# One load per expert matrix instead of two, with the gate and up columns read in groups of four

## The chip, the cores and the metric

The kernel runs on one core of one Trainium2 chip. The metric is the device time of one execution in microseconds (us); three executions of the kernel before took 1219.07 us in the median (1218.62 to 1219.9).

## What is computed

One decoder layer for 256 tokens of width 1024, all in float32. After pooling, attention and a first layer norm comes a mixture of experts: each token goes to 4 of 32 experts, and each expert has three matrices of 1024 x 1024. Cut to what matters:

```python
u2 = layer_norm(x) * (1.0 + scale2) + shift2
logits = u2 @ w_router + b_router              # top 4 of 32, softmax
# for the tokens xb that chose expert e:
g = xb @ w_gate[e] + b_gate[e]
up = xb @ w_up[e] + b_up[e]
g = minimum(g, 7.0); up = clip(up, -7.0, 7.0)
h = g * sigmoid(1.702 * g) * (up + 1.0)
y = h @ w_down[e] + b_down[e]                  # times the router's weight, added to the token's row
x = layer_norm(DN_ALPHA * x + (1.0 + gate2) * moe(u2), ln2_g, ln2_b)
```

The expert matrices are 32 x 3 x 4.19 MB = 402.65 MB and are read once each.

## The kernel before

Every engine has its own hand-written program, with semaphores between them. The first part (`w_ada`, `w_in`, attention, `w_o`) streams its weights through the first six of eight slots of 2 MB in on-chip memory, the `ring`; the last two slots hold attention data. The expert loop then has all eight slots. TensorE is PE in the profile, VectorE DVE, ScalarE ACT, and SyncE (SP) issues the loads.

An expert matrix is loaded as two units of 2 MB (`expert_view`, `expert_source`, L255 to L268). Unit `k` of a matrix is 512 of its rows; partition `p` gets four consecutive rows, which is one run of 16 KB in HBM and one in the slot. The units go in the order gate, up, down, expert after expert. Units 0 to 7 go into the ring as its slots come free (L407 to L413). Units 8 and 9, the up matrix of expert 1, go into four buffers that are free by then (`extra_tiles`, L418 to L425). Every later unit waits on `pe_unit_used`, the count of units that PE has finished, until the unit eight places before it in the ring is used (L428 to L441). The waiting instruction stands in SP's program order, so what is behind it waits too.

PE's loop for an expert (`turn`) does this in order:

- gate: 16 matmuls from two units. The stationary operand is `x_sel` (128 rows of the contraction x 64 selected tokens), the moving operand is a 512-wide half of a row of the weight tile. The lower 64 partitions of the PSUM bank take output columns 0 to 511, the upper 64 take 512 to 1023 (`stream`, L1246). Then 2 bias matmuls (L1258).
- two transposes of the scatter matrix (L1243)
- up: the same from two units, with its bias
- `gather` for the next expert (L1228 to L1237): 48 small bfloat16 matmuls. The stationary operand is 128 columns of `u2_parts`, picked by `feature_cols(k)` with a step of 4, since partition `p` of weight tile `k` holds row `4p + k` of the half.
- four transposes of the hidden tile `h` (L1271, operand also with a step of 4, float32), and `combine` of the previous expert (L1277)
- down: 16 matmuls from two units, after `h_t` is back from ACT

PE waits for each unit's own semaphore before its 8 matmuls (`unit_landed`). There are 32 experts in 8 turns of 4. A branch for experts with more than 64 tokens stands behind the loop and is not taken with these inputs.

Of the kernel before, what the change touches and what calls it, by code (L numbers as in the profile page):

```python
# [16 lines left out]
P = 128  # L17
D = 1024
# [48 lines left out]
RING = [6, 7, 2, 3, 4, 5, 0, 1]  # L67

# [51 lines left out]
def layer_kernel(nc, x, c, positions, w_ada, b_ada, w_in, pool_w, pool_scale, w_pool_out, w_attn_out, w_o,  # L120
# [3 lines left out]
    with ctx:  # L124
# [136 lines left out]
        def expert_view(m):  # L261
            return slot(RING[m % SLOTS]).rearrange("p (k n) -> p k n", k=4)

# [3 lines left out]
        extra_tiles = [[ln_rows[:, 0, :], ln_rows[:, 1, :], x_tok[:, 0, :], x_tok[:, 1, :]],  # L267
                       [late_rows[:, 0, :], late_rows[:, 1, :], late_rows[:, 2, :], ln_tok[:, D:2 * D]]]  # L268

        def expert_source(expert, k):  # L270
            rows = expert_rows[k // 2][bass.ds(expert * D + HALF * (k % 2), HALF), :]
            return rows.rearrange("(p k) n -> p k n", k=4)

        def feature_cols(k):
            return slice(HALF * (k // 4) + k % 4, HALF * (k // 4 + 1), 4)
# [105 lines left out]
        @block.sync  # L381
        def _(sp):
            for t in range(NT):
                sp.dma_start(x_tok[:, t, :], x[0, t * P:(t + 1) * P, :]).then_inc(ld_x[t], 16)
            sp.wait_ge(raw_cleared, 1)
            for m in range(3):
                sp.dma_start(b_ada_raw[32 * m:32 * m + 12, :],
                             b_ada[0].rearrange("(j n) -> j n", j=12)).then_inc(ld_b_ada, 16)

            def wait_used(u):  # L390
                if u[0] == "ada" and u[1] < 4:
                    sp.wait_ge(acc_read, u[1] + 1)
                elif u[0] == "ada":
                    sp.wait_ge(acc_ready, u[1] + 1)
                elif u[0] == "in":
                    sp.wait_ge(job_done, max(n for n, (v, _) in enumerate(jobs) if v == u) + 1)
                elif u[0] == "o":
                    sp.wait_ge(mix_done, 2 * NT)
                else:
                    sp.wait_ge(branch_done, KT // 2)  # L400

            for n, u in enumerate(FRONT):
                if n >= FRONT_SLOTS:
                    wait_used(FRONT[n - FRONT_SLOTS])
                sp.dma_start(unit_view(u), unit_source(u)).then_inc(slot_landed[n % FRONT_SLOTS], 16)  # L405
            last_in_slot = {n % FRONT_SLOTS: u for n, u in enumerate(FRONT)}
            for m in range(SLOTS):  # L407
                if RING[m] < FRONT_SLOTS:
                    wait_used(last_in_slot[RING[m]])
                else:  # L410
                    sp.wait_ge(attn_done, 1)
                sp.dma_start(expert_view(m), expert_source(m // UNITS, m % UNITS)) \
                  .then_inc(slot_landed[RING[m]], 16)  # L413

            def source(m):
                return expert_source(m // UNITS, m % UNITS)

            sp.wait_ge(u2_ready, 2 * NT)  # L418
            sp.dma_start(ln_rows, source(SLOTS)[:, 0:2, :]).then_inc(extra_landed[0], 16)
            sp.wait_ge(gate2_ready, 1)  # L420
            sp.dma_start(late_rows, source(SLOTS + 1)[:, 0:3, :]).then_inc(extra_landed[1], 16)
            sp.wait_ge(part_ready, 3 * NT)
            sp.dma_start(ln_tok[:, D:2 * D], source(SLOTS + 1)[:, 3, :]).then_inc(extra_landed[1], 16)
            sp.wait_ge(seeded, 2 * NT)
            sp.dma_start(x_tok[:, :, :], source(SLOTS)[:, 2:4, :]).then_inc(extra_landed[0], 16)  # L425


            for m in range(SLOTS + EXTRA, BODY * UNITS):  # L428
                before = m - EXTRA - SLOTS
                if before == SLOTS:  # L430
                    sp.wait_ge(pe_unit_used, SLOTS + 1)
                    for r, w in enumerate((ln2_g, ln2_b)):
                        sp.dma_start(ln_rows[:, r, :], w.to_broadcast([P, D])).then_inc(ld_ln2, 16)
                sp.wait_ge(pe_unit_used, before + 1 if before < SLOTS else before + EXTRA + 1)
                sp.dma_start(expert_view(m - EXTRA), source(m)) \
                  .then_inc(slot_landed[RING[(m - EXTRA) % SLOTS]], 16)
            with sp.Fori(1, TURNS) as i:
                for n in range(BODY * UNITS):
                    sp.wait_ge(pe_unit_used, i * (BODY * UNITS) + (n - SLOTS + 1))
                    sp.dma_start(expert_view(n - EXTRA), expert_source(i * BODY + n // UNITS, n % UNITS)) \  # L440
                      .then_inc(slot_landed[RING[(n - EXTRA) % SLOTS]], 16)  # L441


            sp.wait_ge(most_ready, 1)
            most = sp.value_load(most_i[0:1, :], min_val=0, max_val=S)
            with sp.If(most > CAP):
                with sp.Fori(0, NE) as e:
                    sp.wait_ge(ovf_pe, e * (6 * CHUNKS) + 1)
                    for k in range(UNITS):
                        sp.dma_start(expert_view(k), expert_source(e, k)).then_inc(ovf_landed, 16)  # L450
# [578 lines left out]
        def _(pe):  # L1029
# [217 lines left out]
            def stream(dst, lhs, tiles, k0, first, last_one):  # L1247

                for k in range(4):
                    for hf in range(2):  # L1250
                        last = nc.tensor.matmul(dst[hf * CAP:(hf + 1) * CAP, :], lhs(k0 + k),  # L1251
                                                tiles[k][:, hf * HALF:(hf + 1) * HALF],
                                                start=first and k == 0, stop=last_one and k == 3)
                return last

            def add_bias(dst, b, which):
                for hf in range(2):
                    last = nc.tensor.matmul(dst[hf * CAP:(hf + 1) * CAP, :], pick_bias[:, b, :],  # L1258
                                            bias_parts[:, which, hf * HALF:(hf + 1) * HALF],
# [3 lines left out]
            def ring_tiles(m):  # L1263
                return [expert_view(m)[:, k, :] for k in range(4)]
# [4 lines left out]
            def transpose_hidden():  # L1269
                for k in range(4):  # L1270
                    last = nc.tensor.transpose(G_BANK[:, k * P:(k + 1) * P], h[:, feature_cols(k)], ident)  # L1271
# [15 lines left out]
            def turn(i, first):  # L1287
                for j in range(BODY):
                    n0 = UNITS * j
                    b = j % 2  # L1290

                    def unit_landed(k):
                        n = n0 + k
                        if first and SLOTS <= n < SLOTS + EXTRA:
                            pe.wait_ge(extra_landed[n - SLOTS], 32)
                            return
                        m = n if first and n < SLOTS else n - EXTRA
                        s = RING[m % SLOTS]
                        pe.wait_ge(slot_landed[s], i * (16 * BODY * UNITS // SLOTS) + 16 * (FILLS[s] + m // SLOTS + 1))

                    def tiles(k):
                        n = n0 + k
                        if first and SLOTS <= n < SLOTS + EXTRA:
                            return extra_tiles[n - SLOTS]
                        return ring_tiles(n if first and n < SLOTS else n - EXTRA)


                    pe.wait_ge(x_sel_ready, i * BODY + (j + 1))
                    for k in range(2):
                        unit_landed(k)  # L1310
                        stream(G_BANK, lambda kt: x_sel[:, kt, :], tiles(k), 4 * k, k == 0, False) \
# [23 lines left out]
                    pe.wait_ge(h_t_ready, i * BODY + (j + 1))  # L1335
                    for k in range(2):
                        unit_landed(4 + k)
                        stream(Y_BANK, hidden_t, tiles(4 + k), 4 * k, k == 0, k == 1) \
# [7 lines left out]
            with pe.If(most > CAP):  # L1346
                pe.wait_ge(y_ready, NE + 1)
                pe.sem_inc(ovf_pe, 1)
                with pe.Fori(0, NE) as e:
                    pe.wait_ge(ovf_landed, e * (16 * UNITS) + 16 * UNITS)  # L1350
                    for n in range(CHUNKS):
# [11 lines left out]
                        for k in range(2):  # L1363
                            stream(G_BANK, lambda kt: x_sel[:, kt, :], ring_tiles(k), 4 * k, k == 0, False)
                        add_bias(G_BANK, 0, 0)
                        for k in range(2):
                            stream(U_BANK, lambda kt: x_sel[:, kt, :], ring_tiles(2 + k), 4 * k, k == 0, False)
# [4 lines left out]
                        for k in range(2):  # L1372
                            last = stream(Y_BANK, hidden_t, ring_tiles(4 + k), 4 * k, k == 0, k == 1)
# [30 lines left out]
```

## Time and profile before

| | before |
|---|---|
| median of three runs | 1219.07 us |
| the profiled execution, its own time | 1220.92 us |
| its span in the trace | 1219.1 us |
| PE busy | 1111.9 us, 91% of the span |
| DVE busy | 316.3 us, 26% |
| bytes moved | 461.91 MB, mean 379 GB/s |
| bytes read in the expert phase's second half | 427 to 430 GB/s in nearly every slice |
| chain that ended last | PE 48%, DMA 47% |

A matmul's record on PE overlaps the next one, so PE's busy share overstates its work. The chain of waits and the bandwidth by slice tell more: from the thirteenth of 40 slices on, the DMA engines run at the same rate until the end.

### The profile page before, as it was taken

The page shows a single profiled execution, that of the slowest core. Times are in us where ns is not written, and L with a number is a line of the kernel's source. Part 1 is how long each engine was busy: PE and PEld are TensorE (multiplying, and loading weights), DVE is VectorE, ACT ScalarE, POOL GpSimd, SP SyncE. Part 2 cuts the span into 40 slices and gives each one's busy share as a digit, 9 for nine tenths or more (in the row PEclk, how much of TensorE's full clock was granted, in tenths as well). Part 3 has the DMA queues.
Part 4 walks back from the last instruction along what each step waited for, and adds up shares of the span by engine and source line. Part 5 has one row for each costly group of instructions (what it writes and reads, how often), then busy time and mean ns, then how long its engine had stood idle before and what let it go on. Part 6 is the DMA issues. An engine that isn't in the chain of part 4 may idle for free.

```text
span 1219.1 us, 14886 instructions
## 1 busy us (share of the span) xinstructions
PE 1111.9 (91%) x6351; PEld 522.1 (43%) x6351; DVE 316.3 (26%) x584; ACT 157.2 (13%) x261; POOL 22.9 (2%) x30
## 2 busy tenths in 40 slices
PE   4899999998999999999999999999998899989995
PEld 4786887744343333333333333333333333333332
DVE  5557555275111112111111111111111111111113
ACT  1111243114011101100110011001100110011001
POOL 0000210002000000000000000000000000000000
PEclk9999999996999999999999999999999999999998
DMA  9957765656999999999999999999999999999993
GB/s 318 379 198 268 284 242 212 256 219 243 429 383 427 427 428 427 428 427 428 430 428 428 429 427 430 430 428 428 428 428 430 428 428 428 427 430 430 428 428 160
DMA packets 58166, 461.91 MB, mean 379 GB/s; under 512 B 6518, under 2 KB 8182, under 8 KB 33434
## 3 DMA queue, kind: packets, MB, share of 16 engines
q1 hardware_dynamic: 53896, 458.32, 90.7%
q10 hardware_dynamic: 4242, 3.19, 0.9%
q8 instruction: 21, 0.34, 0.1%
q14 instruction: 7, 0.06, 0.0%
HBM read 460.44 MB, written 1.05 MB: 379 GB/s over the span
## 4 chain that ended last, share of the span: by engine, by line
PE 48%; DMA 47%; DVE 2%; ACT 1%; SPq 1%; issue 0%; DVEq 0%
PE bank L1251 23%; DMA ring<-w_up 23%; DMA ring<-w_gate 22%; PE bank L1087 9%; PE bank L1277 3%; PE bank L1236 2%; DMA ring<-w_ada 2%; PE bank L1183 2%; PE bank L1169 2%; PE bank L1079 2%; PE bank L1271 1%; PE bank L1121 1%; SPq L405 1%; PE bank L1137 0%; PE bank L1064 0%; PE bank L1258 0%
## 5 line engine op out<-in xcount | busy, mean ns | idle before, releaser
L1251 PE MATMUL bank<-ring,feat_region 128*64 128x512 f32 x3040 | 679.0, 597 | 68.0 <-DMA ring<-w_up 44.2
L1251 PEld LDWEIGHTS bank<-ring,feat_region 128*64 128x64 f32 x3040 | 209.2, 137 | 512.6 <-issue 391.6
L1087 PE MATMUL bank<-feat_region,ring 128*128 128x256 f32 x512 | 116.3, 387 | 1.4 <-ACT feat_region L488 1.4
L1087 PEld LDWEIGHTS bank<-feat_region,ring 128*128 128x128 f32 x512 | 98.8, 194 | 19.7 <-issue 5.9
L915 DVE TENSOR_TENSOR gate_region<-bank,row_region 128x512 f32<-128x512 f32 x32 | 22.1, 692 | 313.2 <-PE bank L1251 313.2
L898 DVE TENSOR_SCALAR gate_region<-bank 128x512 f32<-128x512 f32 x32 | 22.1, 692 | 238.1 <-PE bank L1258 238.1
L631 ACT ACTIVATE ln_tok<-bank 128x256 f32<-128x256 f32 x32 | 12.3, 385 | 517.2 <-PE bank L1243 517.2
L910 DVE TENSOR_SCALAR acc_region<-bank 128x512 f32<-128x512 f32 x32 | 22.1, 691 | 209.5 <-PE bank L1258 209.5
L1277 PE MATMUL bank<-gate_region,ln_tok 64*128 64x512 f32 x264 | 65.6, 615 | 0.8 <-DVE gate_region L915 0.8
L1236 PEld LDWEIGHTS bank<-row_region,gate_region 128*128 128x128 bf16 x1584 | 56.3, 118 | 20.4 <-issue 20.1
L1236 PE MATMUL bank<-row_region,gate_region 128*128 128x64 bf16 x1584 | 59.9, 199 | 0.0
L719 DVE SCALAR_TENSOR_TENSOR acc_region<-ring,small,acc_region 128x512 f32<-128x512 f32 x76 | 58.6, 772 | 2.7
L636 ACT ACTIVATE feat_region<-bank 128x512 f32<-128x512 f32 x32 | 19.1, 597 | 295.2 <-PE bank L1236 295.2
L1277 PEld LDWEIGHTS bank<-gate_region,ln_tok 64*128 64x128 f32 x264 | 22.7, 186 | 21.1 <-issue 15.5
L1183 PE MATMUL bank<-ring,gate_region 128*128 128x512 f32 x64 | 27.6, 592 | 0.0
L1258 PE MATMUL bank<-bias_parts,attn_region 96*64 96x512 bf16 x128 | 24.8, 381 | 0.0
L1271 PE MATMUL bank<-const,feat_region 128*128 128x128 f32 x128 | 24.0, 310 | 0.0
L908 DVE TENSOR_TENSOR acc_region<-acc_region,gate_region 128x512 f32<-128x512 f32 x32 | 22.0, 686 | 6.7 <-ACT acc_region L634 6.7
L912 DVE SCALAR_TENSOR_TENSOR feat_region<-acc_region 128x512 f32<-128x512 f32 x32 | 22.1, 692 | 1.1
L1079 PE MATMUL bank<-ring,feat_region 128*128 128x512 f32 (+1 forms) x64 | 21.0, 486 | 0.0
L634 ACT ACTIVATE acc_region<-gate_region 128x512 f32<-128x512 f32 x32 | 20.2, 630 | 0.1
L639 ACT ACTIVATE feat_region<-bank 128x512 f32<-128x512 f32 x32 | 19.1, 598 | 0.7
(190 smaller groups left out, 543.6 us busy)
## 6 DMA issues: line engine op xcount, KB each, us to landing
ring<-w_gate SPq DMA_DIRECT2D x64, 2048.0 KB, 32.1
ring<-w_down SPq DMA_DIRECT2D x64, 2048.0 KB, 35.4
ring<-w_up SPq DMA_DIRECT2D x62, 2048.0 KB, 35.2
ring<-w_ada SPq DMA_DIRECT2D x12, 2048.0 KB, 16.0
ring<-w_in SPq DMA_DIRECT2D x9, 2048.0 KB, 11.8
ring<-w_o SPq DMA_DIRECT2D x2, 2048.0 KB, 9.8
ring<-w_pool_out SPq DMA_DIRECT2D x1, 2048.0 KB, 9.7
row_region<-w_up SPq DMA_DIRECT2D x1, 1536.0 KB, 9.8
```

What stands on the lines that cost most here:

```text
L719: ins = nc.vector.scalar_tensor_tensor(out=acc, in0=w[:, k, :], scalar=c_silu[:, k:k + 1], in1=acc, op0=ALU.mult, op1=ALU.add)
L898: nc.vector.tensor_scalar(gate_min, G_BANK[:, :], SWIGLU_LIMIT, None, ALU.min) \
L910: chain(nc.vector.tensor_scalar(up_c, U_BANK[:, :], SWIGLU_LIMIT, -SWIGLU_LIMIT, ALU.min, ALU.max), 2)
L1079: last = nc.tensor.matmul(dst[:, cols], u_t[:, k, t * P:(t + 1) * P], w[:, k, :], start=k == 0, stop=k == KT - 1)
L1087: last = nc.tensor.matmul(dst[:, q * S:(q + 1) * S], w[:, k, f * P:(f + 1) * P], u_t[:, k, :], start=k == 0, stop=k == KT - 1)
L1169: last = nc.tensor.matmul(bank[b + n % 2][:, q * S:(q + 1) * S], w[:, k, f * P:(f + 1) * P], src[:, k, :], start=k == 0, stop=k == kk - 1)
L1183: last = nc.tensor.matmul(bank[2 + 2 * t + hf][:, :], gates[:, k, t * P:(t + 1) * P], unit_view(u)[:, k % 4, hf * HALF:(hf + 1) * HALF], s ...
L1236: last = nc.tensor.matmul(M_BANK[:, k * CAP:(k + 1) * CAP], u2_parts[:, m, t, feature_cols(k)], pick_tok[:, b, t, :], start=(t, m) == (0, ...
L1251: last = nc.tensor.matmul(dst[hf * CAP:(hf + 1) * CAP, :], lhs(k0 + k), tiles[k][:, hf * HALF:(hf + 1) * HALF], start=first and k == 0, st ...
L1258: last = nc.tensor.matmul(dst[hf * CAP:(hf + 1) * CAP, :], pick_bias[:, b, :], bias_parts[:, which, hf * HALF:(hf + 1) * HALF], start=Fals ...
L1271: last = nc.tensor.transpose(G_BANK[:, k * P:(k + 1) * P], h[:, feature_cols(k)], ident)
L1277: last = nc.tensor.matmul(bank[2 * t + hf][:, :], scatter_t[rows, b, t, :], values[rows, :], start=False, stop=stop)
```

## The change

An expert matrix is now one load. `PAIRS` = 4 double slots, each made of two neighbouring slots of the ring, take the place of eight slots; partition `p` gets eight consecutive rows of the matrix, one run of 32 KB. Tile `k` of a matrix then holds rows `8p + k`. The first SP wait for a double slot is the wait for both its halves, and each later load waits until both units' worth of matmuls on the old content is done; `pe_unit_used` still rises twice per matrix. PE waits once for a matrix.

Since the contraction rows of tile `k` are now `8p + k`, `feature_cols` has a step of 8 for the gather. For the down product the hidden tile has to deliver features `8p + k` too. This is had by having PE read the gate and up tiles (and their biases) in groups: `half_cols` takes from every eight columns the first four for the lower half of the bank and the last four for the upper, as a moving operand of 128 groups of 4 with a step of 8. The transposes of `h` keep their step of 4. Down is read as before (`out_cols`). The up matrix of expert 1 still lies in the four spare buffers, and PE waits for both of their semaphores at once.

```diff
+        def matrix_view(q):
+            s = RING[2 * (q % PAIRS)]
+            return ring[:, s * SLOT:(s + 2) * SLOT].rearrange("p (k n) -> p k n", k=KT)
...
+        def matrix_source(expert, k):
+            return expert_rows[k][bass.ds(expert * D, D), :].rearrange("(p k) n -> p k n", k=KT)

         def feature_cols(k):
-            return slice(HALF * (k // 4) + k % 4, HALF * (k // 4 + 1), 4)
+            return slice(k, D, KT)
+
+        def half_cols(tile, hf):
+            return tile.rearrange("p (a k) -> p a k", k=KT)[:, :, 4 * hf:4 * hf + 4]
...
-                sp.wait_ge(pe_unit_used, before + 1 if before < SLOTS else before + EXTRA + 1)
-                sp.dma_start(expert_view(m - EXTRA), source(m)) \
-                  .then_inc(slot_landed[RING[(m - EXTRA) % SLOTS]], 16)
+                sp.wait_ge(pe_unit_used, 2 * (ahead + 1) if ahead < PAIRS else 2 * (ahead + 2))
+                sp.dma_start(matrix_view(q - 1), source(q)) \
+                  .then_inc(slot_landed[RING[2 * ((q - 1) % PAIRS)]], 16)
...
-                for n in range(BODY * UNITS):
-                    sp.wait_ge(pe_unit_used, i * (BODY * UNITS) + (n - SLOTS + 1))
+                for q in range(BODY * MATRICES):
+                    sp.wait_ge(pe_unit_used, i * (BODY * UNITS) + 2 * (q - PAIRS + 1))
...
-                                                tiles[k][:, hf * HALF:(hf + 1) * HALF],
+                                                cols(tiles[k0 + k], hf),
...
+                    matrix_landed(1)
                     for k in range(2):
-                        unit_landed(2 + k)
-                        stream(U_BANK, lambda kt: x_sel[:, kt, :], tiles(2 + k), 4 * k, k == 0, False) \
+                        stream(U_BANK, lambda kt: x_sel[:, kt, :], tiles(1), 4 * k, k == 0, False) \
                             .then_inc(pe_unit_used, 1)
```

SP's program from the first loads into freed slots to the loop, before. Each row is a DMA with its shape and the semaphore that it waits for; `x2` means two such in a row.

```order
L435 DMA ring<-w_down 128x4096 [waits pe_unit_used] x2
L435 DMA ring<-w_gate 128x4096 [waits pe_unit_used] x2
L435 DMA ring<-w_up 128x4096 [waits pe_unit_used] x2
L435 DMA ring<-w_down 128x4096 [waits pe_unit_used] x2
L433 DMA pool_region<-ln_g 128x1024 [waits pe_unit_used]
L433 DMA pool_region<-ln_b 128x1024
L435 DMA ring<-w_gate 128x4096 [waits pe_unit_used] x2
```

The same place with the change:

```order
L441 DMA ring<-w_down 128x8192 [waits pe_unit_used]
L441 DMA ring<-w_gate 128x8192 [waits pe_unit_used]
L441 DMA ring<-w_up 128x8192 [waits pe_unit_used]
L441 DMA ring<-w_down 128x8192 [waits pe_unit_used]
L439 DMA pool_region<-ln_g 128x1024 [waits pe_unit_used]
L439 DMA pool_region<-ln_b 128x1024
L441 DMA ring<-w_gate 128x8192 [waits pe_unit_used]
```

The order of matrices is unchanged; each pair of loads became one, which waits for what the second of the pair waited for.

PE's program in the first expert, up and the gather behind it, before (`feat_region` holds `x_sel`, `row_region` the pick matrix, `gate_region` `u2_parts`):

```order
L1251 MATMUL bank<-ring,feat_region 64x512 [waits slot2_landed]
L1251 MATMUL bank<-ring,feat_region 64x512 x7
L1251 MATMUL bank<-ring,feat_region 64x512 [waits slot3_landed]
L1251 MATMUL bank<-ring,feat_region 64x512 x7
L1258 MATMUL bank<-bias_parts,attn_region 64x512 x2
L1236 MATMUL bank<-row_region,gate_region 128x64 [waits picked,scatter_t_ready]
L1236 MATMUL bank<-row_region,gate_region 128x64 x47
```

With the change:

```order
L1257 MATMUL bank<-ring,feat_region 64x512 [waits slot2_landed]
L1257 MATMUL bank<-ring,feat_region 64x512 x15
L1264 MATMUL bank<-bias_parts,attn_region 64x512 x2
L1242 MATMUL bank<-row_region,gate_region 128x64 [waits picked,scatter_t_ready]
L1242 MATMUL bank<-row_region,gate_region 128x64 x47
```

The matmuls are the same in number and order; the wait in the middle of a matrix is gone, and the wait at its front is for all 4 MB.

## Rows read from the trace of the kernel before

**Rows 1.** The page: bandwidth by slice, DMA packets, the chain by engine.

```profile
GB/s 318 379 198 268 284 242 212 256 219 243 429 383 427 427 428 427 428 427 428 430 428 428 429 427 430 430 428 428 428 428 430 428 428 428 427 430 430 428 428 160
DMA packets 58166, 461.91 MB, mean 379 GB/s; under 512 B 6518, under 2 KB 8182, under 8 KB 33434
PE 48%; DMA 47%; DVE 2%; ACT 1%; SPq 1%; issue 0%; DVEq 0%
```

**Rows 2.** Chain of waits, 570 to 700 us: start us, us, what.

```profile
573.15 3.65 PE bank L1251 x16
576.80 0.22 PE bank L1258 x2
577.02 1.72 PE bank L1236 x48
578.74 0.61 PE bank L1271 x4
579.35 1.92 PE bank L1277 x8
581.27 7.04 PE bank L1251 x32
...
588.48 33.57 DMA ring<-w_gate
...
676.57 33.57 DMA ring<-w_gate
```

**Rows 3.** Chain of waits, 200 to 420 us, PE's first two experts.

```profile
289.29 2.69 PE bank L1236 x48
...
292.65 9.28 PE bank L1251 x32
...
302.52 7.02 PE bank L1251 x32
...
314.01 13.88 PE bank L1251 x64
...
339.97 13.88 PE bank L1251 x64
```

**Rows 4.** SP's issues in order of time, 290 to 375 us: start, us, line, what.

```profile
298.55 3.76 SPq L435 DMA_DIRECT2D ring<-w_down  x2
...
343.59 3.76 SPq L435 DMA_DIRECT2D ring<-w_gate  x2
350.46 3.76 SPq L435 DMA_DIRECT2D ring<-w_up  x2
```

**Rows 5.** Windows: us, busy of PE, PEld, DVE, ACT, POOL, PEclk, DMA share, GB/s.

```profile
44.00:58.00 14.00, 12.59 (x46) 10.56 (x47) 7.52 (x28) 4.36 (x9) 0.00 (x0) 1.00 1.05 387
196.00:205.00 9.00, 8.92 (x47) 7.65 (x47) 3.44 (x7) 4.72 (x9) 0.00 (x0) 1.00 1.02 414
294.00:299.00 5.00, 5.00 (x18) 1.49 (x16) 0.00 (x0) 0.00 (x0) 0.57 (x2) 0.69 0.00 0
342.00:344.00 2.00, 2.00 (x12) 0.72 (x10) 0.00 (x0) 0.00 (x0) 0.00 (x0) 1.00 0.21 78
```

**Rows 6.** DMA view, 676.57 to 1117.05 us: packets of the stretch.

```profile
DMA packets 12960, 188.75 MB, mean 429 GB/s; under 512 B 1440, under 2 KB 1440, under 8 KB 1440
```

**Rows 7.** Chain of waits, 1150 to 1220 us: the end.

```profile
1154.36 35.41 DMA ring<-w_up
...
1189.81 3.65 PE bank L1251 x16
...
1197.94 7.04 PE bank L1251 x32
```

**Rows 8.** Weight loads by form: count, busy us, mean ns, idle before.

```profile
L1236 PEld LDWEIGHTS bank<-row_region,gate_region 128*128 128x128 bf16 x1584 | 56.3, 118 | 20.4 <-issue 20.1 <-DVE row_region L863 0.4
L1271 PEld LDWEIGHTS bank<-const,feat_region 128*128 128x128 f32 x128 | 18.0, 210 | 0.0
L1243 PEld LDWEIGHTS bank<-const,row_region 128*128 128x128 f32 x64 | 6.4, 141 | 20.0 <-issue 20.0
```

**Rows 9.** One line's instructions (L1052): ns min/median/max.

```profile
L1052 PEld LDWEIGHTS bank<-small,ada_parts x16: 104/104/291, 18.7 to 41.2; 96*128 96x128 bf16 x16
```

More of the change, by code:

```diff
@@ L67 @@
 RING = [6, 7, 2, 3, 4, 5, 0, 1]
+PAIRS = SLOTS // 2
+MATRICES = 3
 C_IDENT, C_PERM, C_TRI = 0, 128, 256
@@ L406, in _ @@
             last_in_slot = {n % FRONT_SLOTS: u for n, u in enumerate(FRONT)}
[L407 to L416, printed above, removed]
+            for q in range(PAIRS):
+                for m in (2 * q, 2 * q + 1):
+                    if RING[m] < FRONT_SLOTS:
+                        wait_used(last_in_slot[RING[m]])
+                    else:
+                        sp.wait_ge(attn_done, 1)
+                sp.dma_start(matrix_view(q), matrix_source(q // MATRICES, q % MATRICES)) \
+                  .then_inc(slot_landed[RING[2 * q]], 16)
@@ L422, in _ @@
             sp.wait_ge(part_ready, 3 * NT)
-            sp.dma_start(ln_tok[:, D:2 * D], source(SLOTS + 1)[:, 3, :]).then_inc(extra_landed[1], 16)
+            sp.dma_start(ln_tok[:, D:2 * D], source(PAIRS)[:, 7, :]).then_inc(extra_landed[1], 16)
             sp.wait_ge(seeded, 2 * NT)
[L425 to L431, printed above, removed]
+            sp.dma_start(x_tok[:, :, :], source(PAIRS)[:, 2:4, :]).then_inc(extra_landed[0], 16)
@@ L448, in _ @@
                     sp.wait_ge(ovf_pe, e * (6 * CHUNKS) + 1)
-                    for k in range(UNITS):
-                        sp.dma_start(expert_view(k), expert_source(e, k)).then_inc(ovf_landed, 16)
+                    for k in range(MATRICES):
+                        sp.dma_start(matrix_view(k), matrix_source(e, k)).then_inc(ovf_landed, 16)
             for t in range(NT):
@@ L1245, in transpose_scatter, with stream @@
                 return last
-            def stream(dst, lhs, tiles, k0, first, last_one):
+            def stream(dst, lhs, tiles, k0, first, last_one, cols=half_cols):
                 for k in range(4):
@@ L1288, in turn, with matrix_landed @@
                 for j in range(BODY):
-                    n0 = UNITS * j
+                    q0 = MATRICES * j
                     b = j % 2
[L1292 to L1295, printed above, removed]
+                    def matrix_landed(k):
+                        q = q0 + k
+                        if first and q == PAIRS:
+                            for landed_half in extra_landed:
+                                pe.wait_ge(landed_half, 32)
                             return
-                        m = n if first and n < SLOTS else n - EXTRA
-                        s = RING[m % SLOTS]
-                        pe.wait_ge(slot_landed[s], i * (16 * BODY * UNITS // SLOTS) + 16 * (FILLS[s] + m // SLOTS + 1))
+                        m = q if first and q < PAIRS else q - 1
+                        s = RING[2 * (m % PAIRS)]
+                        pe.wait_ge(slot_landed[s],
+                                   i * (16 * BODY * MATRICES // PAIRS) + 16 * (FILLS[s] + m // PAIRS + 1))
                     def tiles(k):
[L1302 to L1305, printed above, removed]
+                        q = q0 + k
+                        if first and q == PAIRS:
+                            return extra_tiles
+                        return ring_tiles(q if first and q < PAIRS else q - 1)
                     pe.wait_ge(x_sel_ready, i * BODY + (j + 1))
+                    matrix_landed(0)
                     for k in range(2):
-                        unit_landed(k)
-                        stream(G_BANK, lambda kt: x_sel[:, kt, :], tiles(k), 4 * k, k == 0, False) \
+                        stream(G_BANK, lambda kt: x_sel[:, kt, :], tiles(0), 4 * k, k == 0, False) \
                             .then_inc(pe_unit_used, 1)
@@ L1372, in _ @@
                         for k in range(2):
-                            last = stream(Y_BANK, hidden_t, ring_tiles(4 + k), 4 * k, k == 0, k == 1)
+                            last = stream(Y_BANK, hidden_t, ring_tiles(2), 4 * k, k == 0, k == 1, out_cols)
                         last.then_inc(ovf_pe, 1)
```

43 lines of the change are left out of this document (23 added, 20 removed).

## The prediction

> **What bounds the kernel now.** I read the page first. Bandwidth by slice is flat at 427 to 430 GB/s from the thirteenth slice to the last but one, and the chain that ended last is half DMA, half PE [rows 1]. The chain in the middle of the run shows why: it goes from a load straight to a load, and PE stands in it only for short pieces [rows 2]. Two w_gate pieces, three experts apart, start at 588.48 and 676.57 us: 88.09 us for nine matrices, 29.36 us an expert, 9.79 us a matrix, 12.583 MB / 29.36 us = 428.5 GB/s. PE alone would need less. While it still works on what was loaded ahead, its down and next gate start at 314.01 and again at 339.97 us [rows 3], 25.96 us an expert. So PE has 3.4 us to spare in each expert, and what counts is when the DMA stream becomes unbroken, how fast it runs, and what PE still does once the last matrices have landed.
>
> The stream is not unbroken from the start. It stands still in 294 to 299 us, until the first slot is free, and again around 342 to 344 us, at 78 GB/s [rows 5]: the two units in the spare buffers are not refilled, so SP waits for PE's eleventh unit before it issues the next gate load, at 343.59 us [rows 4]. From there nothing interrupts it. 87 matrices remain (96 less the nine already issued), 365 MB, 852 us at 428.5 GB/s. Behind it PE finishes: the last half of the last up at 1189.81 us, then bias, gather, transposes, combine and down, which starts at 1197.94 [rows 7].
>
> **Start of the stream, +3.4 us.** The load of gate of expert 3 now waits for the twelfth unit, as the second half did before. That was issued 3.43 us after the first: the row of the pair is 3.76 us long and its second issue takes 0.33 of it [rows 4], so 343.59 becomes 347.02. The same delay at the first refill (298.55 to about 302 us) adds nothing of its own: the four double loads from there carry 4 x 9.79 = 39.2 us of transfer, which with the two small loads ends at about 345 us, still before 347. After 347 each double load is issued ahead of the stream's need: the next two wait for gate and up of expert 2, 7 and 15 us later, against 9.8 and 19.6 us of transfer. What stands behind the longer wait on SP is only further loads of the same stream. In steady state three matrices, 29 us, are queued when PE begins one, so the coarser grain starves nothing there.
>
> **End, +3.4 us.** The last up must have landed whole before its first matmul: 7.04 us of matmuls behind the landing, the length of a whole matrix, in place of 3.65 for a half [rows 2, 7]. That is 3.39 us. The last down lands 9.8 us after it, before PE comes to it. The same exchange inside each expert is hidden by the 3.4 us of spare time: PE does 7.0 + 4.5 us behind up, by then down has landed; after down it reaches gate about as that lands.
>
> **The gather.** Its stationary operand (bfloat16) is read with a step of 8 elements, 16 bytes, instead of 8 bytes. No row has that operand at that step. A load with contiguous bfloat16 takes 104 ns [rows 9], the gather's with 8 bytes 118 ns [rows 8]: +14 ns for 64 lines of 16 bytes instead of 16. Float32 with 16 bytes' step (the transposes of h) takes 210 ns, contiguous 141 [rows 8]: +69 ns for 128 lines instead of 32. Per additional line that is 0.29 or 0.72 ns. The gather goes from 64 to 128 lines, so 19 to 46 ns on each load. It has 48 at 1.72 us, 36 ns apart [rows 2], and whether a longer load shows depends on whether the loads or something else set that 36. Bounds: 0, and 48 x 46 ns = 2.2 us. I take 48 x 19 ns = 0.9 us, from the row of the same type. Four gathers count: the one before the loop, those of experts 0 and 1 (they delay the twelfth unit), and the one behind the last up. +3.6 us, bounds 0 and 8.8. The other 29 lie in PE's spare time, 0.9 against 3.4 us.
>
> The Trainium skill ("SBUF — State Buffer", section on the DMA port swizzle) says that on-chip memory has lines of 16 bytes, that an access pays when it crosses to a new line, and that two hits per line are wanted. By it the gather (two hits before, one after) loses and the gate and up tiles (runs of four float32, four hits, as before) lose nothing. The trace agrees as far as it goes: 210 against 141 ns. It has no price for the bfloat16 case; by the rule alone the sum could be anywhere in my bounds.
>
> **Gate and up with a step.** Instructions, columns and order are as before; the moving operand becomes 128 runs of 16 bytes. No row shows a strided moving operand. Matmuls of a pair pass at 7.02 us / 32 = 219 ns each [rows 3], one column per tick of 2.4 GHz for 512 columns, so the operand is asked for one 16-byte line in four ticks (1.7 ns), while the gather's loads today get through 64 lines in 36 ns. I take 0; the bound below is 0 too, since nothing is read faster. The upper bound is a doubling, taken up below. Biases: 0.22 us a pair [rows 2], nothing either way.
>
> **The rate of the stream.** In the long even stretch 12960 packets make 188.75 MB, of which 1440 are tiny, 16 for each of the 90 loads [rows 6]: a data packet is one run of 16 KB, 8 for each engine and load. The front's loads have 2 KB runs (64 per engine and load), those of w_o 4 KB (32), and move 387 and 414 GB/s [rows 5]. Per 2.097 MB that is 5419, 5066 and 4894 ns. From 2 KB to 16 KB: 525 ns / 56 packets = 9.4 ns for each packet; from 4 KB to 16 KB: 172 / 24 = 7.2 ns. A matrix with 32 KB runs has 8 packets fewer on each engine, 75 ns (58 by the lower price), over 87 matrices 6.5 us (5.0). Bounds: 0, if a run of 32 KB still goes as two packets of 16, and 13 us, if nothing but pure transfer is left: 4894 - 8 x 9.4 = 4819 ns, 1.5% of 852 us. I take -6.5, the fit over the widest range of rows.
>
> The Trainium skill ("DMA: Bandwidth & Descriptors", "Latency and other measured facts") warns of a row pitch at large powers of two: full speed is lost from 512 KiB on (slightly there, by half at 4 MiB). The pitch between partitions here goes from 16 to 32 KB, far below. By the rule the rate stays; at the 3% that it shows for 512 KiB the stream would be 26 us longer. No row here shows a pitch effect.
>
> **Sum.** 3.4 + 3.4 + 3.6 + 0 - 6.5 = +3.9 us on the profiled execution's own 1220.92 us (span 1219.1 and 1.8 around it): 1224.8. The median of the runs is 1.85 us lower, so against it 1219.07 + 3.9 = 1223.0 us.
>
> **Rivals.** (B) The gather's loads are not what sets its 36 ns: 3.4 + 3.4 - 6.5 = +0.3, 1219.4 us, no change. For it: in the half-clock stretch the first gather took 2.69 us [rows 3], not twice 1.72, so something other than the clock takes part, and that need not be the load. Against: 118 over 104 ns. (C) 32 KB runs are cut into 16 KB packets: 3.4 + 3.4 + 3.6 = +10.4, 1229.5 us. For it: nothing in the trace is longer than 16 KB. (D) The other side, faster: all that the stream loses against pure transfer belongs to the border between runs or loads and goes: -13 + 6.8 + 0 to 3.6, so 1212.8 to 1216.5 us. It wins as soon as the stream runs above about 432.0 GB/s, where 852 us shrink by 6.8, with the gather free. For it: two of the three packet sizes fit a fixed price, and the fit leaves open what part belongs to a load. (E) The strided operand halves the pace of gate and up: +14 us an expert, 40 us against the stream's 29.4, PE becomes the bound for all 32 experts: 293 + 32 x 40 + 15, about 1590 us. It decides from 3.4 us an expert, a quarter more on gate and up. Against it: the four ticks per line. (F) PE's waits are longer (9.8 less gate's 7.6 is 2.2 us before up) and its clock falls to half; it was at half after idle stretches before the loop, and the first gate took 9.28 in place of 7.02 us [rows 3]. 2.3 us each time, hidden once per expert, so this costs only at the end: about +2 on the sum.
>
> **Chances.** Sum as written 0.42, B 0.23, C 0.18, D 0.12, E 0.03, F 0.02. Below 0.2% (2.4 us) a change can't be told from none here. A part of the first case falls inside it (gather nearer 0), and a part of B outside it: faster 0.13, no change 0.26, slower 0.61. The range runs from the upper end of D to the sum of C with a dearer gather: 1216.5 to 1233; about 0.1 lies below and 0.08 above.
>
> **What would show it.** Packets of 32 KB: some 700 tiny ones and 5760 data packets in a stretch of 188.75 MB, at 431.8 GB/s, an expert in 29.14 us. The load of gate of expert 3 issued near 347 plus two or three times the gather's growth. The gather at 2.6 us in place of 1.72. After the last up has landed, a piece of 7.0 us. The forecast is wrong if the matmul of gate and up leaves 219 ns, if the data packets stay at 16 KB, or if the DMA stream shows gaps after 350 us.

## The result: 0.3% slower

Seven runs of the changed kernel took 1223.41 us in the median (1222.42 to 1225.49), seven of the kernel before in the same sessions 1219.67. The ratio is 1.0032, 95% interval 1.0022 to 1.0042: 3.7 us slower, with 3.9 forecast. The profiled execution took 1223.46 us (span 1221.7), 2.5 more than that of before.

The page of the changed kernel: bandwidth by slice, DMA packets, the chain by engine, the gather's weight loads and matmuls, gate and up and down.

```profile
GB/s 317 379 198 283 268 242 239 249 221 207 412 362 428 429 434 431 435 432 429 429 431 432 436 432 431 429 431 430 433 435 432 430 429 431 433 435 432 431 429 95
DMA packets 44487, 461.90 MB, mean 378 GB/s; under 512 B 4999, under 2 KB 6663, under 8 KB 31915
PE 63%; DMA 32%; DVE 2%; ACT 1%; SPq 1%; issue 0%; DVEq 0%
L1257 PE MATMUL bank<-ring,feat_region 128*64 128x512 f32 x3040 | 683.3, 606 | 26.7 <-DMA ring<-w_up 25.9
L1242 PEld LDWEIGHTS bank<-row_region,gate_region 128*128 128x128 bf16 x1584 | 98.3, 170 | 20.8 <-issue 20.4
L1242 PE MATMUL bank<-row_region,gate_region 128*128 128x64 bf16 x1584 | 101.9, 226 | 0.0
```

Three things are to be seen against [rows 1] and [rows 8]. The stream is faster, around 432 instead of 428 GB/s. There are 13,700 packets fewer. And the gather's weight loads take 170 ns where they took 118.

PE's chain at the first experts, 280 to 420 us (start, us, what), answers to [rows 3]:

```profile
288.42 3.06 PE bank L1242 x48
...
292.15 8.65 PE bank L1257 x32
...
308.64 3.01 PE bank L1242 x48
...
314.12 13.88 PE bank L1257 x64
...
341.33 13.88 PE bank L1257 x64
```

Each full gather grew from 1.72 to 3.01 us, so PE alone needs 27.21 us for an expert (314.12 to 341.33) instead of 25.96. SP's issues there, to be read against [rows 4]:

```profile
300.84 0.33 SPq L441 DMA_DIRECT2D ring<-w_down  x1
...
348.39 0.33 SPq L441 DMA_DIRECT2D ring<-w_gate  x1
355.26 0.33 SPq L441 DMA_DIRECT2D ring<-w_up  x1
362.87 0.33 SPq L441 DMA_DIRECT2D ring<-w_down  x1
375.77 0.35 SPq L446 DMA_DIRECT2D ring<-w_gate  x1
```

The load of gate of expert 3 moved from 343.59 to 348.39 us. The chain of two later stretches, 570 to 710 us and 1140 us to the end, is to be read against [rows 2] and [rows 7]:

```profile
604.85 8.78 PE bank L1257 x32
613.63 0.23 PE bank L1264 x2
613.86 3.02 PE bank L1242 x48
616.89 0.54 PE bank L1280 x4
617.43 1.92 PE bank L1286 x8
619.35 13.91 PE bank L1257 x64
633.25 0.02 issue
633.27 29.81 DMA ring<-w_up
663.08 0.04 issue
663.12 8.78 PE bank L1257 x32
```

```profile
1187.67 7.09 PE bank L1257 x32
1194.75 0.23 PE bank L1264 x2
1194.98 3.02 PE bank L1242 x48
1198.01 0.54 PE bank L1280 x4
1198.55 1.92 PE bank L1286 x8
1200.47 7.04 PE bank L1257 x32
```

PE starts an up with a wait for its load every second expert, 58.27 us apart: 29.14 us an expert, 431.9 GB/s. The last up starts at 1187.67 us, while before the second half of the last up started at 1189.81 [rows 7]. So the last up was there 2.1 us earlier than before. What follows takes 34.0 us to the end of the span in place of 29.3. That is 4.7 us more: 3.4 for the half matrix and 1.3 for the gather.

### The profile page after: what moved, and what is told of

It reads as the page before. It is cut to its first block, busy times and chain, and to the rows that moved or that the text cites. A ratio compares the mean times of both kernels' runs of the same rounds, so it can differ in the third digit from the quotient of the medians.

```text
span 1221.7 us, 14600 instructions
## 1 busy us (share of the span) xinstructions
PE 1156.5 (95%) x6351; PEld 568.5 (47%) x6351; DVE 316.3 (26%) x584; ACT 155.5 (13%) x261; POOL 22.6 (2%) x30
## 3 DMA queue, kind: packets, MB, share of 16 engines
HBM read 460.44 MB, written 1.05 MB: 378 GB/s over the span
## 4 chain that ended last, share of the span: by engine, by line
PE 63%; DMA 32%; DVE 2%; ACT 1%; SPq 1%; issue 0%; DVEq 0%
PE bank L1257 35%; DMA ring<-w_up 30%; PE bank L1093 9%; PE bank L1242 5%; PE bank L1286 3%; DMA ring<-w_ada 2%; PE bank L1189 2%; PE bank L1175 2%; PE bank L1085 2%; PE bank L1280 1%; PE bank L1127 1%; SPq L410 1%; PE bank L1264 1%; PE bank L1143 0%; PE bank L1070 0%; PE bank L1101 0%
## 5 line engine op out<-in xcount | busy, mean ns | idle before, releaser
L1257 PEld LDWEIGHTS bank<-ring,feat_region 128*64 128x64 f32 x3040 | 216.7, 139 | 468.1 <-issue 432.4
L1242 PEld LDWEIGHTS bank<-row_region,gate_region 128*128 128x128 bf16 x1584 | 98.3, 170 | 20.8 <-issue 20.4
L1242 PE MATMUL bank<-row_region,gate_region 128*128 128x64 bf16 x1584 | 101.9, 226 | 0.0
```

Of the source, the lines that this page charges most:

```text
L1242: last = nc.tensor.matmul(M_BANK[:, k * CAP:(k + 1) * CAP], u2_parts[:, m, t, feature_cols(k)], pick_tok[:, b, t, :], start=(t, m) == (0, ...
```

## The experiments

Each was timed beside the kernel before; that one's median was 1219.8 us with the first four kernels, 1220.2 with the next four and 1220.3 with the last four. Medians are given, and ratios to before with their 95% interval.

### Where the faster stream comes from

**Two loads per matrix, 16 KB runs.**

```diff
-                sp.dma_start(matrix_view(q - 1), source(q)) \
-                  .then_inc(slot_landed[RING[2 * ((q - 1) % PAIRS)]], 16)
+                for part in (slice(0, 4), slice(4, 8)):
+                    sp.dma_start(matrix_view(q - 1)[:, part, :], source(q)[:, part, :]) \
+                      .then_inc(slot_landed[RING[2 * ((q - 1) % PAIRS)]], 16)
```

> The changed kernel with each matrix loaded by two loads (tiles 0 to 3, then 4 to 7), so runs of 16 KB; waits, slots and strides as changed. My theory (each run costs an engine 9.4 ns on top of its bytes): the stream falls back from 431.9 to 428.5 GB/s, 29.36 us an expert, +6.5 us on the changed kernel, about 1230. Rival (the rate came from something else in the change, such as fewer waits of SP or the order of rows): rate stays near 431.9, time near 1223.5.

1229.84 us, ratio 1.0088 (1.0072 to 1.0103): 6.4 us slower than the changed kernel. This alone would also fit a price per load.

**One load per matrix, 16 KB runs, and the same with 8 KB runs.** The row order is cut into h = 2 or h = 4 chunks; gate and up are read contiguously, and the gather has a step of 4 or 2 elements.

```diff
-            return expert_rows[k][bass.ds(expert * D, D), :].rearrange("(p k) n -> p k n", k=KT)
+            return expert_rows[k][bass.ds(expert * D, D), :].rearrange("(h p k) n -> p h (k n)", h=2, k=4)
```

> One load of 4 MB per matrix, but with the row order of before: a partition gets two runs of four rows, 16 KB each. Gate and up are read contiguously and the gather with a step of 4. Theory of a price per run: 428.5 GB/s, start and end still 3.4 us later each, gather as before, so before + 6.8 = 1226.5. Rival, a price per load (its completion writes): 16 instead of 32 KB does not matter, 431.9 GB/s, before + 0.3 = 1220.

1225.8 us, ratio 1.0058 (1.0044 to 1.0072).

> As the kernel with one load of two 16 KB runs per partition, with four runs of 8 KB (rows 256h + 2p + k). Price per run of 9.4 ns: (4819 + 16 x 9.4) ns for 2.097 MB = 422 GB/s, 852 us of stream become 865, so before + 6.8 + 13 = 1239.5; the gather reads with a step of 2 elements, 1.72 us or less. Price per load: no difference to the kernel with 16 KB runs.

1239.01 us, ratio 1.0163 (1.0150 to 1.0177). The windows of 700 to 1100 us of the kernels with one load of 8 KB, of 16 KB and of 32 KB runs (the last is the changed kernel; columns as in [rows 5]):

```profile
700.00:1100.00 400.00, 362.66 (x2212) 137.10 (x2210) 59.20 (x119) 38.63 (x61) 0.00 (x0) 0.97 1.01 422
```

```profile
700.00:1100.00 400.00, 366.68 (x2211) 140.19 (x2209) 59.28 (x120) 38.62 (x61) 0.00 (x0) 0.97 1.01 429
```

```profile
700.00:1100.00 400.00, 382.67 (x2230) 157.17 (x2228) 61.33 (x125) 39.55 (x63) 0.00 (x0) 0.98 1.00 432
```

With the number of loads held, 422, 429 and 432 GB/s follow the length of the run. Per 2.097 MB that is 4969, 4888 and 4854 ns, with 16, 8 and 4 packets on each engine: 10 and 8.5 ns for each packet. (The rates are rounded to 1 GB/s, so the second of these can be off by 3 ns.) The price per run stands, the price per load falls: with 16 KB runs the same stretch shows 429 GB/s with one load and 428 with two, the rate of before. In the kernel with two loads the rows of neighbouring partitions lie 32 KB apart as in the changed kernel, in the one with one load 16 KB, so this distance isn't what makes the rate either.

### The gather

**The changed kernel with a step of 4, the kernel before with a step of 8.**

```diff
 def feature_cols(k):
-    return slice(k, D, KT)
+    return slice(HALF * (k // 4) + k % 4, HALF * (k // 4 + 1), 4)
```

The kernel before gets the opposite edit, `slice(k, D, KT)`; its transposes of `h` keep their step of 4.

> The changed kernel with the gather's stationary operand read with a step of 4 elements as before (the rows gathered are then not those that the weights stand in: only the time counts). Theory: the gather goes back from 3.02 to 1.72 us; three full ones on the path and 0.37 us of the first, 4.3 us faster than the changed kernel, about 1219.1; stream rate unchanged at 431.9. Rival (the gathers lie in PE's spare time anyway and the late start comes from the loads): within 1 us of the changed kernel.

1221.03 us, ratio 1.0014 (1.0005 to 1.0023): 2.4 us less than the changed kernel, not 4.3; why not is told further down. Its trace has the gathers at 1.72 us and the load of gate of expert 3 at 345.21 us, 3.2 earlier.

> The kernel before with only the gather's stationary operand read with a step of 8 elements (the rows gathered are then not those that the weights stand in: only the time counts). Theory: gather 3.02 us instead of 1.72, +4.3 us, about 1223.9. Rival: the rate of the gather in the changed kernel came from its surroundings, and here it stays near 1.72 us and 1219.7.

1225.24 us, ratio 1.0039 (1.0025 to 1.0053): 5.1 us slower than before in the medians, and 4.3 in the spans of the profiled executions (1223.4 and 1219.1), as expected. The gather's growth needs nothing but its own step. Chain of waits of this kernel, 300 to 350 us:

```profile
309.96 3.03 PE bank L1236 x48
...
315.45 13.88 PE bank L1251 x64
```

**The gather's operand packed.** `u2_parts` is stored by weight tile, and ACT, POOL and DVE read `u2` with the step.

```diff
-                nc.scalar.activation(u2_parts[:, m, t, :], u2[:, t, :], ACT.Copy)
+                nc.scalar.activation(u2_parts[:, m, t, :].rearrange("p (k a) -> p k a", k=KT),
+                                     u2[:, t, :].rearrange("p (a k) -> p k a", k=KT), ACT.Copy)
```

> The changed kernel with u2_parts stored by weight tile, so that the gather's stationary operand is contiguous; ACT, POOL and DVE read u2 and write with the step instead, in the part ahead of the loop. Theory: gather at 25 to 30 ns a matmul, 1.2 to 1.45 us instead of 3.02; three on the path and part of the first: 5 to 6 us less than the changed kernel, about 1218, if the copies ahead of the loop do not grow. Rival: the strided copies grow by more than that, since the last of them ends before the first gather.

1224.6 us (1220.47 to 1225.28), ratio 1.0027 (1.0016 to 1.0038): the rival. The gather's weight loads fell to 99 ns, but the copies grew. The page's row for ACT's copies, in this kernel:

```profile
L588 ACT ACTIVATE gate_region<-ln_tok 128x1024 bf16<-128x1024 f32 x6 | 12.3, 2064 | 4.0 <-DVE ln_tok L858 3.5 <-POOL ln_tok L1020 0.6
```

A copy took 1051 ns in the changed kernel and takes 2064 here. The first load into a freed slot is issued at 304.35 instead of 300.84 us. In the loop the gather no longer sets the pace between up and the transposes of `h`: they wait for DVE, and an expert takes 25.98 us, no better than with the step of 4.

### The strided moving operand, and the clock

```diff
-            return tile.rearrange("p (a k) -> p a k", k=KT)[:, :, 4 * hf:4 * hf + 4]
+            return tile[:, hf * HALF:(hf + 1) * HALF]
```

> The changed kernel with gate, up and their biases read contiguously, without the groups of four (their columns then come in another order than the down matrix wants: only the time counts). My theory: the strided moving operand costs nothing, so the same time within 1 us, 219 ns a matmul, and the lower clock after PE's waits (8.78 us for up in place of 7.04) stays. Rival: the slow ups come from the stride; then they vanish here.

1224.34 us, ratio 1.0030 (1.0018 to 1.0042). Nothing is gained. The median matmul of gate, up and down is 592 ns in before, in the changed kernel and here, and 32 of them pass in 7.02 us in all three. The slow ups stay as well. What they are is seen in windows of the changed kernel around one of them, which begins at 1158.53 us:

```profile
1156.00:1158.00 2.00, 0.66 (x6) 0.20 (x2) 1.52 (x5) 0.99 (x2) 0.00 (x0) 1.00 1.14 492
1158.00:1160.00 2.00, 1.48 (x6) 0.50 (x8) 0.83 (x2) 0.00 (x0) 0.00 (x0) 0.73 0.91 393
1160.00:1162.00 2.00, 2.00 (x8) 0.68 (x6) 0.00 (x0) 0.00 (x0) 0.00 (x0) 0.50 0.99 426
```

PE waited 1.86 us for the load, and the granted clock (the third column from the right) then fell to 0.50, that is 1.2 GHz. The up took 8.78 us in place of 7.09, so that PE came later to the next up and waited for it for 0.17 us only. This explains the rhythm of two experts. But a wait of this length doesn't always bring the low clock: of the thirteen waits of 1.85 to 1.88 us for an up in this trace nine are followed by it. After the other four (the ups that begin at 575.71, 896.28, 925.41 and 954.56 us) the clock stays at 1.00 and the up takes 7.09 us. What decides between them is not shown. PE's timeline has one of each kind (start, us, what, the wait before it in brackets):

```profile
838.00 8.78 PE L1257 MATMUL bank<-ring,feat_region 128*64 128x512 f32 x32 [1.87 <-DMA ring<-w_up]
...
896.28 7.09 PE L1257 MATMUL bank<-ring,feat_region 128*64 128x512 f32 x32 [1.88 <-DMA ring<-w_up]
```

Before, the waits in an expert were three, of 0.65, 1.24 and 1.00 us, and the clock stayed at 1.00.

### The start and the end

**Three matrices in halves.** Each half is loaded when its half of the double slot is free and PE waits for it alone: down of expert 1, gate of expert 3, up of expert 31. The last turn is written out behind the loop.

```diff
+                if i * BODY * MATRICES + q in HALVED:
+                    sp.wait_ge(pe_unit_used, used - 1)
+                    sp.dma_start(view[:, 0:4, :], rows[:, 0:4, :]).then_inc(landed_sem, 16)
+                    sp.wait_ge(pe_unit_used, used)
+                    sp.dma_start(view[:, 4:8, :], rows[:, 4:8, :]).then_inc(half_landed, 16)
```

> The changed kernel with three matrices loaded in two halves, each as soon as its half of the double slot is free, and PE waiting for each half: the first load into a freed slot (down of expert 1), gate of expert 3 and up of expert 31; the last turn is written out for that. Theory: the start is 3.4 us and the end 3.4 us earlier, 6.8 us less than the changed kernel, about 1216.6. Rival (the coarser waits cost nothing, the loss is the gather's and the clock's): within 1 us of the changed kernel.

1223.17 us, ratio 1.0028 (1.0019 to 1.0037). My expectation of 1216.6 us failed. The chain of this kernel from 880 us to its end:

```profile
1099.87 31.36 DMA ring<-w_up
...
1131.28 9.69 PE bank L1271 x32
...
1161.15 7.02 PE bank L1271 x32
...
1188.37 7.02 PE bank L1271 x32
...
1201.09 7.04 PE bank L1271 x32
```

The last wait for a load ends at 1131.28 us. From there PE is never early: two experts at its own 27.2 us bring it to the last up at 1188.37. The first half of that up landed at 1184.7 us, 3.7 us before PE came to it, and the second at 1189.6, so PE started only 1.2 us ahead of the whole matrix. The spare time of PE had shrunk to 29.14 - 27.21 = 1.93 us by the gather, and the low clock takes 1.7 of that (here 2.6 after a wait of 3.4 us).

**The last turn written out, nothing halved.**

> The changed kernel with its last turn written out behind the loop on SP and PE, and nothing halved. Theory: this code has to be loaded by the same DMA engines, 16 KB at a time and each on one of them for about 1.05 us, two of them before the third last expert; that engine's share of each matrix then lands 1 to 1.5 us later, the up of expert 29 makes PE wait longer at the lower clock, and the end is 1 to 2 us later: 1224.5 to 1225.5. Rival: written-out code costs nothing, 1223.4, and the halved ends failed for another reason.

1227.28 us, ratio 1.0058 (1.0044 to 1.0071), 3.9 us slower than the changed kernel, more than the 1 to 2 us that I expected. Its chain at the end:

```profile
1157.85 31.78 DMA ring<-w_up
...
1189.68 8.78 PE bank L1271 x32
```

The last up starts 2.0 us later than in the changed kernel, and it is one of those at the lower clock, 1.7 us more, now on the path that sets the end. Both together are the 3.7 us between the spans (1225.4 and 1221.7).

This kernel, and not the changed one, is what the kernel with halves is to be compared with, since both have the turn written out. Against it the halves won 4.1 us in the medians (1223.17 and 1227.28) and 3.1 in the spans (1222.3 and 1225.4). The last up starts 1.3 us earlier there, at 1188.37 in place of 1189.68, and takes 7.02 us in place of 8.78: that is the 3.1. The 1.3 is the halved last up. Whether the clock is the halves' doing isn't shown.

The page of the kernel with halves, which has the same written-out turn, shows more code being loaded: 26 instruction packets on queue 8, as in the kernel written out, against 21 in the changed kernel.

```profile
q8 instruction: 26, 0.43, 0.1%
```

The trace has 16 landing events for each load, one per DMA engine. In the changed kernel the last of them comes 1.9 us behind the first throughout; in the kernel with halves 2.9 us up to gate of expert 29 and 4.5 from its up on, in the one written out 1.9 and from the same load on 3.2, at the end 3.4. A matrix is there when its last engine is done, so one late engine holds up every load after it. My explanation is that this engine had to carry code packets (1.0 to 1.1 us each). It is argued and not shown: the engines aren't named in the trace, and of the four such packets ahead of 1180 us only the one at 1124 us stands right before the jump, in both kernels. Those near 1098 and 1147 us changed nothing or less than 0.1 us, the one near 1172 us nothing or 0.2.

**Halves at the start only.**

```diff
+HALVED = (5, 9)
```

> The changed kernel with only two matrices of the first turn in halves, down of expert 1 (the first load into a freed slot) and gate of expert 3; no code added behind the first turn. Theory: the stream starts 3.4 us earlier and keeps its rate, so 3.4 us less than the changed kernel, about 1220.0. Rival (the start is not a cost of its own; the run with three halved matrices gained nothing because nothing was there to gain): within 1 us of 1223.4.

1223.82 us, ratio 1.0033 (1.0022 to 1.0045): nothing gained. SP's issues and the windows show why:

```profile
345.65 0.33 SPq L442 DMA_DIRECT2D ring<-w_gate  x1
...
376.47 0.35 SPq L447 DMA_DIRECT2D ring<-w_gate  x1
```

```profile
358.00:360.00 2.00, 2.00 (x12) 0.66 (x10) 0.67 (x2) 0.00 (x0) 0.00 (x0) 1.00 0.67 279
...
378.00:380.00 2.00, 2.00 (x12) 0.62 (x10) 0.00 (x0) 0.00 (x0) 0.00 (x0) 1.00 0.78 311
```

The first half of gate of expert 3 is issued 2.7 us earlier than in the changed kernel, as meant. The next gate load, a turn of the ring later, is issued at 376.47, no earlier than there (375.77): it waits for PE to finish down of expert 2, and PE with the long gather sets that. The stream, being ahead, has drained by then and shows gaps, at 279 GB/s around 359 us and at 311 around 379. A window of 2 us is rough (the changed kernel has one at 328 GB/s, 376 to 378 us), but longer ones say the same: 380 GB/s in 374 to 384 us against 423 in the changed kernel, 419 against 427 in 350 to 400. Besides, the landing events of one load are 3.4 us apart in this kernel from the load on that lands at 401 us (1.7 to 1.9 in the changed one). So its fastest engine stays 1.4 to 1.5 us ahead of the changed kernel's, but its slowest is no earlier at all: it lands the same matrix at 420.4 us, in the changed kernel at 420.2. What held that engine I can't tell. A code packet falls there, at 393.1 us, but the changed kernel has one at 392.6 without such a jump.

### Start in halves with the operand packed another way, and ups in halves

**`u2_parts` packed, with copies that walk `u2` in its own order; then also every up in two loads.**

```diff
-                nc.scalar.activation(u2_parts[:, m, t, :], u2[:, t, :], ACT.Copy)
+                nc.scalar.activation(u2_parts[:, m, t, :].rearrange("p (k a) -> p a k", k=KT),
+                                     u2[:, t, :].rearrange("p (a k) -> p a k", k=KT), ACT.Copy)
```

```diff
+                if q % MATRICES == 1:
+                    halves = up_half[q // MATRICES % 2]
```

> The two halves at the start and u2_parts stored by weight tile, this time with the copies walking u2 in its own order (contiguous float32 reads, bfloat16 writes 256 bytes apart). Theory: start -3.4 us; gather as short as the hidden path of DVE lets it be, 4.24 us from the end of up to down in place of 5.48, three times, and 0.4 of the first: -4.1; so 1223.4 - 7.5 = 1216, if ACT's copies stay near 1.05 us. Rival: they take 2 us as in the other packed kernel, the first gather is 3.5 us later, and it is 1219.5.

1236.62 us, ratio 1.0127 (1.0111 to 1.0142).

> As the kernel before it, with every up matrix in two loads of 16 KB runs and PE waiting for each half on its own semaphore (in the loop, no code added behind). Theory: the end gains 3.2 us, the spare time of PE in an expert, and the stream loses 29 x 0.075 = 2.2 us by the shorter runs: 1 us less than the kernel before it, 1215 to 1218.5. Rival: the end gains nothing, since PE comes no earlier to the last up: 2 us more.

1235.24 us, ratio 1.0122 (1.0107 to 1.0138). Both are far off, and the row of ACT's copies in the first of them says why:

```profile
L599 ACT ACTIVATE gate_region<-ln_tok 128x1024 bf16<-128x1024 f32 x6 | 28.0, 4884 | 3.0 <-DVE ln_tok L869 3.0
```

A copy that writes 2-byte elements 256 bytes apart takes 4.88 us, not 1.05. The first load into a freed slot is issued at 315.21 us instead of 300.84. Ups in halves take 1.4 us off that, near the 1 us forecast but inside the scatter of the runs (the two intervals overlap), and on a kernel that is worse as a whole. No version here beats the kernel before.

## Why the prediction was right

**Rate of the stream.** Forecast 431.8 GB/s and 29.14 us an expert by 9.4 ns for each run; measured 431.9 and 29.14. The packet counts agree too: 5269 data packets of 32 KB in 700 to 1100 us. Case C (runs cut to 16 KB) and case D (pure transfer speed) are out, and the kernels with 8 and 16 KB runs follow the same price per run with the number of loads per matrix held.

**Gather.** Taken at +0.9 us, bounds 0 and 2.2; it is +1.3. The estimate per 16-byte line from the bfloat16 rows (0.29 ns) was low, the one from the float32 rows (0.72) near: the load went from 118 to 170 ns, 0.8 ns for each of 64 more lines. The spacing of the matmuls grew by half of that, from 36 to 63 ns. So both steps of my estimate were off: the load grew by 52 ns, outside the 19 to 46 that I gave, and I had every ns of it show. That these two errors work against each other, and that 1.3 came near 0.9, is luck. (The 104 ns that I took for a contiguous load were another instruction's; the gather's own takes 99 in the kernel with the packed operand.) The first gather, at the lower clock, grew by only 0.4, where I had counted a full one. Four gathers make 4.3, forecast 3.6. Case B is out: with nothing but the step of the loads changed, in the kernel before, the gather takes 3.03 us.

The Trainium skill ("SBUF — State Buffer", section on the DMA port swizzle) wants two hits on each line of 16 bytes for the full rate. The traces agree in direction: the gather with one hit per line lost. They differ at two hits: the gather's load takes 118 ns there, and 99 with four hits (the kernel with 8 KB runs, a step of 2) or with eight (packed), so two weren't enough. Gate and up, with runs of four float32, lost nothing (32 matmuls in 7.02 us either way), so case E is out as well.

**Start.** 3.4 us for the half matrix, 2.6 for two full gathers and 0.4 for the first are 6.4 (forecast 3.4 + 2.7 = 6.1). Measured are 4.8 (343.59 to 348.39). The rest comes from two differences of the one execution: the part ahead of the loop ended 0.9 us earlier, and the clock rose sooner in the first gate, which took 8.65 us in place of 9.28. The kernel with gate and up read contiguously has the same program up to there and shows how far this scatters: its first gather starts at 289.14 us in place of 288.42, its first gate takes 9.10 us, and the load is issued at 349.51.

**End.** 3.4 and 1.3 us, as read from both chains.

**Sum.** +4.8 at the start, -6.5 by the rate, -0.4 by landing events that lie closer together (1.9 instead of 2.35 us), makes the -2.1 us at the last up. With 4.7 behind it that is +2.6, the difference of the spans. The forecast for the profiled execution was +3.9, 1224.8 us, and it took 1223.46. The medians differ by 3.7, close to the 3.9. The 1.5 us that this pair of executions won at the start by scatter is about what lies between 2.6 and 3.7, but no trace of a second pair is there to show it. So the terms are each right in sign and to within some 1.3 us; that their sum came within 0.2 us of the medians is partly luck.

**What the prediction had wrong in its parts.** It added the terms as if each could be had or lost by itself. They share PE's spare time. I had it at 3.4 us an expert less 0.9; with the gather it is 1.9, and the clock of case F uses most of that where it falls. So the start's 3.4 us weren't won back by the halves at the start, in part because the ring's next turn waits for PE, in part because one engine lagged for a reason that is open. Of the end's 3.4 us the halved last up won 1.3. And with the gather alone back at a step of 4 the kernel gains 2.4, not 4.3. In its chain the last up starts 3.1 us earlier and the gather behind it is 1.3 shorter, 4.4 together as forecast, but this up is now one of the slow ones, 8.79 us, on the path:

```profile
1184.55 8.79 PE bank L1257 x32
```

-3.1 - 1.3 + 1.7 = -2.7 is the difference of its span (1219.0) to the changed kernel's.

**Case F**, given 0.02, is true in its mechanism: PE's waits got longer (1.86 us) and the clock fell after nine of thirteen of them. Its price was about right too, 1.7 us where 2 was said, and it was right that it is hidden except at the last up. In the profiled execution of the changed kernel the last up happened to be one after a short wait (0.17 us) and cost nothing. That the sum leaves this term out and still holds is luck: in the kernel with the step of 4 and in the one written out the last up was a slow one and cost the 1.7 us.

## What to carry to other kernels

Where loads bound a kernel, fit the time per run of contiguous bytes from the packet sizes that the profile already has. That gave the new rate to within a tenth of a per cent, and it says what is left to win. Making the unit of transfer twice as large costs half a unit of compute at the front of the stream and half at its end (3.4 us each here), so the gain in rate has to be long enough to pay for both. Count the other engine's spare time as a budget that all terms draw on. When one of them uses it up, undoing another can gain less than its own term, or nothing.

## What was not expected of the hardware

- The stationary operand of a 128 x 128 bfloat16 matmul costs 99 ns to load when contiguous, 118 with elements 8 bytes apart and 170 with 16 bytes.
- ACT's copy of 128 x 1024 float32 to bfloat16 took 1.05 us straight, 2.06 us with the input read 32 bytes apart, and 4.88 us with the output written 256 bytes apart.
- With a turn written out behind the loop the profile has five more code packets of 16 KB, and the last landing event of a load came 1.3 to 1.6 us later behind the first from one of them on. That the packet caused it is not shown.
- TensorE's granted clock fell to 0.50 after nine of thirteen waits of 1.85 to 1.88 us for an up, which then took 8.78 us in place of 7.09, and stayed at 1.00 after the other four. With three waits of 0.65 to 1.24 us in an expert it stayed at 1.00 throughout the loop. The length of one wait doesn't tell which it will be.
